# Prompt attention with scores two steps ahead: the turns issued first, then the scores, with a third probability buffer

### What does this kernel compute?

```python
def attn_prompt(q, k, v, q_idx, k_idx, w_idx):
    topk = min(TOPK_MAX, S // 4)                 # 256
    def blk(args):
        qb, qib, wb, pos = args
        sc = indexer_scores(qib, wb, k_idx)
        sc = jnp.where((key_pos[None, :] <= pos[:, None])[None], sc, -jnp.inf)
        _, idx = lax.top_k(sc, topk)
        valid = idx <= pos[None, :, None]
        return sparse_attend(qb, _gather_rows(k, idx), _gather_rows(v, idx), valid)
    ...

def sparse_attend(q, k_sel, v_sel, valid):       # 8 heads of 64, 2 key/value heads
    logits = jnp.einsum('btgrd,btkgd->btgrk', qg, k_sel) * (d ** -0.5)
    logits = jnp.where(valid[:, :, None, None, :], logits, -jnp.inf)
    p = jax.nn.softmax(logits, axis=-1)
    return jnp.einsum('btgrk,btkgd->btgrd', p, v_sel).reshape(Bsz, T, H * d)
```

### Which lines change?

In each step TensorE issues the turns of step p, then the scores of step p+2, then the product with the values of step p-1. Two steps of scores go ahead of the loop. VectorE and ScalarE take their work in the matching order: VectorE the leftover copy of the turns of p and then the logits of p+2; ScalarE the copies of the turns of p and then the exponentials of p+2, so that the exponentials of p+1 now stand ahead of the copies of p in its list. A third buffer for the probabilities (and for their maxima) is added; for it the scratch tiles of the selection move. On VectorE the four pieces of the first selection in the loop go around the logits of step 1, and the later pieces come one step earlier.

```diff
--- before.py
+++ after.py
@@ -53,10 +53,10 @@
 PASSES = 32
 HALF = PASSES // 2
 SEL_ORDER = (5, 4, 3, 2, 1, 0, 6)
-SEL_STEP = {0: ((1, 0), (1, 1)), 1: ((1, 2), (1, 3))}
+SEL_STEP = {}
 for _m in range(2, 7):
     for _k in range(4):
-        SEL_STEP[4 * _m - 6 + _k] = ((_m, _k),)
+        SEL_STEP[4 * _m - 7 + _k] = ((_m, _k),)
 
 
 ROWS = {}
@@ -468,7 +468,7 @@
         O_KV += [R(17, 1024 * n) for n in range(4)]
         O_NSP, O_ROWS = R(21), R(21, 256)
         MASK_USED = (1, 3, 4, 6)
-        O_EQ, O_CUM, O_GT, O_EQS = (R(5 + n) for n in range(4))
+        O_EQ, O_CUM, O_CUMS, O_GT, O_EQS = H(0), H(1), R(6), R(7), R(8)
         MASK_AT = 32 - 9
         O_TOKRMS = O_AT
         y_rows = o["y_prompt"].rearrange("b (t p) d -> p (b t) d", p=P)
@@ -494,7 +494,12 @@
         O_QB = R(9, 528)
         O_QI = R(9, 528 + 256)
         O_ZS, O_WM = R(23), R(23, 128)
-        O_PB = [[R(14, 1024 * (2 * t + g)) for g in range(2)] for t in range(2)]
+        O_PB = [[R(14, 1024 * (2 * t + g)) for g in range(2)] for t in range(2)] + [[R(5, 1024 * g) for g in range(2)]]
+
+        def probs_at(p, g):
+
+            return R(14, 1024 * (2 + g) + 512) if p > 15 and p % 3 == 2 else O_PB[p % 3][g]
+
         O_PTT = [[R(14, 1024 * (4 + 2 * t + g)) for g in range(2)] for t in range(2)]
         O_M1, O_RS = R(21, 800), R(23, 512)
         neg_s = S(O_NEG, 528).bitcast(BF16)
@@ -780,7 +785,7 @@
         S_SUM, S_NMX, S_RS = O_SMALL + 84, O_SMALL + 100, O_SMALL + 102
         M_RAW, M_NEED = O_SMALL + 132, O_SMALL + 140
         O_HIST, O_REJ, O_ABOVE = O_SMALL + 12, R(9), R(9, 128)
-        M_MX, M_NMX, M_SUM, M_RS, M_SMX = (O_SMALL + i for i in (148, 156, 12, 28, 36))
+        M_MX, M_NMX, M_SUM, M_RS, M_SMX = (O_SMALL + i for i in (148, 160, 12, 28, 36))
 
         ACR, XDT, BTK = ((R(2), R(2, 512)), (R(8, 512), R(8, 768)), (R(10, 256), R(10, 384)))
         ACS, LDC, DM, MM, CTS, XDD, CBM = R(2, 1028), R(2, 1032), R(3), R(3, 512), R(8), R(10), R(10, 512)
@@ -1419,7 +1424,7 @@
                             ring = Dr if g and k0 else A
                             bank = ring.open()
                             for k in range(k0, min(k0 + 4, b + 1)):
-                                mm = T(B(bank, [[1, P]], P * (k - k0)), S(O_PB[p % 2][g] + P * k, P))
+                                mm = T(B(bank, [[1, P]], P * (k - k0)), S(probs_at(p, g) + P * k, P))
                             ring.close(mm)
                     turned[p] = A.count.n, Dr.count.n
 
@@ -1460,12 +1465,13 @@
                 A.use(AB_FEW)
                 Dr.use(DB_MORE)
                 qk(0)
+                qk(1)
                 for p in range(32):
-                    if p < 31:
-                        qk(p + 1)
+                    turns(p)
                     if p % 4 == 1 and p > 4:
                         scales(p // 4 - 1)
-                    turns(p)
+                    if p < 30:
+                        qk(p + 2)
                     if p:
                         pv(p - 1)
                     if p >= MASK_AT:
@@ -1914,8 +1920,8 @@
                     if j < 6:
                         act.activation(score(j), S(O_CUM, P * (j + 3)), ACT.Copy, bias=-BIG, scale=BIG).then_inc(neg_ready, 1)
                         return
-                    step.only(act.activation(neg_s[:, 1024:1024 + NS], S(O_CUM + 1024, NS), ACT.Copy, bias=-BIG, scale=BIG))
-                    step(act.activation(neg_s[:, 0:1024].rearrange("q (r p) -> q r p", r=RUN), S(O_CUM, 1024).rearrange("q (p r) -> q r p", r=RUN),
+                    step.only(act.activation(neg_s[:, 1024:1024 + NS], S(O_CUMS + 1024, NS), ACT.Copy, bias=-BIG, scale=BIG))
+                    step(act.activation(neg_s[:, 0:1024].rearrange("q (r p) -> q r p", r=RUN), S(O_CUMS, 1024).rearrange("q (p r) -> q r p", r=RUN),
                                         ACT.Copy, bias=-BIG, scale=BIG))
                     act.sem_inc(neg_ready, 1)
 
@@ -1926,8 +1932,8 @@
                     b, i, done = PAIRS[p]
                     for g in range(2):
                         act.wait_ge(logits_ready, l * 64 + 2 * p + g + 1)
-                        x = S(O_PB[p % 2][g], P * (b + 1))
-                        act.activation(x, x, ACT.Exp, bias=S(M_NMX + 2 * (p % 2) + g, 1),
+                        x = S(probs_at(p, g), P * (b + 1))
+                        act.activation(x, x, ACT.Exp, bias=S(M_NMX + 2 * (p % 3) + g, 1),
                                        accum_out=S(M_SUM + 8 * (done % 2) + 2 * i + g, 1)).then_inc(probs_ready, 1)
 
                 def turned(p):
@@ -1944,12 +1950,13 @@
 
                 A.use(AB_FEW)
                 probs(0)
+                probs(1)
                 for p in range(32):
-                    if p % 4 == 2 and p < 24:
+                    if p % 4 == 1 and p < 24:
                         negated(p // 4 + 1)
                     turned(p)
-                    if p < 31:
-                        probs(p + 1)
+                    if p < 30:
+                        probs(p + 2)
                 A.use(AB)
                 ended(act, l, 8, wait=False)
                 for oc in range(OCT + 1):
@@ -2735,7 +2742,7 @@
 
                 def select_sample(k):
 
-                    eq, cum = S(O_EQS, TOK), S(O_CUM, TOK)
+                    eq, cum = S(O_EQS, TOK), S(O_CUMS, TOK)
                     if k == 0:
                         dve.wait_ge(neg_ready, l * 7 + 6)
                         step(dve.tensor_tensor_scan(cum, eq, eq, 0.0, ALU.add, ALU.max))
@@ -2773,11 +2780,11 @@
                         for g in range(2):
                             bank = Dr.next()
                             settle(dve)
-                            Dr.done(dve.tensor_tensor_reduce(out=S(O_PB[p % 2][g] + c0, w), in0=bank[:, 0:w], in1=mask, scale=HD ** -0.5, scalar=-3e38,
-                                                             op0=ALU.add, op1=ALU.max, accum_out=S(M_MX + 4 * (p % 2) + 2 * g + c, 1)), wait=(c0 + w == full))
+                            Dr.done(dve.tensor_tensor_reduce(out=S(probs_at(p, g) + c0, w), in0=bank[:, 0:w], in1=mask, scale=HD ** -0.5, scalar=-3e38,
+                                                             op0=ALU.add, op1=ALU.max, accum_out=S(M_MX + 4 * (p % 3) + 2 * g + c, 1)), wait=(c0 + w == full))
                     k = (full + 511) // 512
                     for g in range(2):
-                        dve.tensor_reduce(S(M_NMX + 2 * (p % 2) + g, 1), S(M_MX + 4 * (p % 2) + 2 * g, k), AX.X, ALU.max, negate=True).then_inc(logits_ready, 1)
+                        dve.tensor_reduce(S(M_NMX + 2 * (p % 3) + g, 1), S(M_MX + 4 * (p % 3) + 2 * g, k), AX.X, ALU.max, negate=True).then_inc(logits_ready, 1)
 
                 def turned(p):
                     b = PAIRS[p][0]
@@ -2813,16 +2820,20 @@
                         dve.tensor_reduce(S(S_NMX + gq, 1), S(M_SMX + 9 * gq, 9), AX.X, ALU.max, negate=True).then_inc(slog_ready, 1)
 
                 logits(0)
+                select(1, 0)
+                select(1, 1)
+                logits(1)
+                select(1, 2)
+                select(1, 3)
                 for p in range(32):
-                    if p < 31:
-                        logits(p + 1)
                     if p % 4 == 0 and p:
                         reciprocals(p // 4 - 1)
+                    turned(p)
                     if p % 4 == 1 and p > 4:
                         scales(p // 4 - 1)
-                    turned(p)
-                    if p % 4 == 1 and p > 4:
                         heads(p // 4 - 1)
+                    if p < 30:
+                        logits(p + 2)
                     for m, k in SEL_STEP.get(p, ()):
                         if m < 6:
                             select(m, k)
```

### Where does the old version spend its time?

The page is one execution under the profiler, slowest core; times in us unless marked ns, Lnnn a source line. Parts: engine busy times, 40 slices in busy tenths (PEclk is TensorE's granted clock), DMA queues, the critical chain, the costliest instruction groups (busy, mean ns, idle before and its releaser), DMA issues.

```text
span 3218.5 us, 56238 instructions
## 1 busy us (share of the span) xinstructions
PE 3014.0 (94%) x20185; PEld 2635.5 (82%) x20185; DVE 1604.0 (50%) x3493; ACT 1334.5 (41%) x2398; POOL 262.7 (8%) x334
## 2 busy tenths in 40 slices
PE   7999878889999999999989997889899999999998
PEld 5899433558999999999989963346599999999998
DVE  4565699764722322322556567986474222222234
ACT  4433688665522122122443247866564211211234
POOL 1012321011000000000000141100300000000000
PEclk8999989989999999999999998999899999999999
DMA  6622365026311111111432343620642111111124
GB/s 201 163 65 69 108 236 184 2 100 196 99 52 43 48 46 43 48 46 46 116 89 55 69 131 132 209 92 2 230 129 63 45 46 50 46 42 52 46 72 139
DMA packets 356491, 293.60 MB, mean 91 GB/s; under 512 B 85288, under 2 KB 319206, under 8 KB 356024
## 3 DMA queue, kind: packets, MB, share of 16 engines
q1 hardware_dynamic: 325036, 186.21, 19.8%
q0 software_dynamic: 31152, 104.76, 10.5%
q10 hardware_dynamic: 108, 0.11, 0.0%
HBM read 273.33 MB, written 9.78 MB: 88 GB/s over the span
## 4 chain that ended last, share of the span: by engine, by line
PE 64%; DVE 6%; issue 3%; ACT 2%; DMA 1%; POOL 0%; DVEq 0%; ACTq 0%; POOLq 0%; SPq 0%
PE bank L859 44%; PE bank L876 11%; PE bank L843 2%; DVE arena L2635 2%; PE bank L1436 1%; PE bank L1410 1%; DMA arena<-in_cache_v,page_idx 1%; PE bank L917 1%; ACT arena L1902 1%; DVE w_lo L2107 1%; PE bank L1241 0%; PE bank L1370 0%; PE bank L1499 0%; POOL arena L725 0%; ACT w_hi L1629 0%
## 5 line engine op out<-in xcount | busy, mean ns | idle before, releaser
L859 PE MATMUL bank<-h_hi,w_hi 128*128 128x352 f32 x2736 | 891.7, 326 | 11.7 <-DVE arena L2261 7.2
L859 PE MATMUL bank<-h_lo,w_hi 128*128 128x352 f32 x2736 | 880.0, 322 | 0.0
L859 PE MATMUL bank<-h_hi,w_lo 128*128 128x352 f32 x2736 | 879.2, 321 | 0.0
L2107 DVE TENSOR_TENSOR w_lo<-weights,w_hi 128x1024 fp32r<-128x1024 f32 x250 | 306.4, 1225 | 678.0 <-ACT w_hi L1629 671.5
L859 PEld LDWEIGHTS bank<-h_hi,w_hi 128*128 128x128 f32 x2736 | 515.9, 189 | 17.2 <-issue 13.7
L859 PEld LDWEIGHTS bank<-h_lo,w_hi 128*128 128x128 f32 x2736 | 516.5, 189 | 0.3
L859 PEld LDWEIGHTS bank<-h_hi,w_lo 128*128 128x128 f32 x2736 | 515.2, 188 | 0.0
L1629 ACT ACTIVATE w_hi<-weights 128x1024 fp32r<-128x1024 f32 x250 | 264.1, 1056 | 453.3 <-PE bank L859 294.6
L843 PEld LDWEIGHTS bank<-arena 128*128 128x128 f32 (+2 forms) x1717 | 199.3, 148 | 163.3 <-issue 95.3
L843 PE MATMUL bank<-arena 128*128 128x128 f32 (+2 forms) x1717 | 271.1, 290 | 46.1 <-ACT arena L1939 15.8
L876 PE MATMUL bank<-g_hi,w_hi 128*128 128x352 f32 (+2 forms) x768 | 255.7, 333 | 11.1 <-DVE arena L767 5.4
(11 more groups left out here) (396 smaller groups left out, 4369.6 us busy)
## 6 DMA issues: line engine op xcount, KB each, us to landing
arena<-in_w_ada SPq DMA_DIRECT2D x96, 512.0 KB, 4.5
weights<-in_w_down SPq DMA_DIRECT2D x48, 512.0 KB, 3.9
weights<-in_w_gate SPq DMA_DIRECT2D x44, 512.0 KB, 3.8
weights<-in_w_up SPq DMA_DIRECT2D x44, 512.0 KB, 3.8
weights<-in_w_in SPq DMA_DIRECT2D x66, 256.0 KB, 3.8
weights<-in_w_down SPq DMA_DIRECT2D x32, 448.0 KB, 3.6
weights<-in_w_out SPq DMA_DIRECT2D x96, 128.0 KB, 2.9
weights<-in_w_out SPq DMA_DIRECT2D x48, 256.0 KB, 3.1
```

Source lines behind the costliest of these rows:

```text
L859: mm = pe.matmul(bank[:, 0:TC], wt[:, w], xt[:, x], start=(k + m == 0), stop=(k == n_k - 1 and m == 2))
L2107: dve.tensor_tensor(w_lo[:, w], S(O_W + n % 2 * UNIT, UNIT), w_hi[:, w].bitcast(F32), ALU.subtract).then_inc(unit_lo, 1)
```

### How fast was the old version?

| | |
|---|---|
| device time, median of 3 runs | 3246.48 us (3241.76 to 3248.98) |
| span of the profiled execution, first to last instruction | 3218.5 us |
| TensorE busy (matmul) | 3014.0 us, 94% |
| VectorE busy | 1604.0 us, 50% |
| ScalarE busy | 1334.5 us, 41% |
| mean granted TensorE clock | 0.967 of full speed |

### Did it help?

New time over old: 1.0268, so slower.

The changed kernel took 3333.25 us (median of 4 runs, 3327.34 to 3337.4) against 3247.73 us before (4 runs): ratio of the runs 1.0268, 95% interval 1.025 to 1.0285. It is 85.5 us slower, inside the stated range.

What follows compares the result with a forecast made beforehand. TensorE was taken to set the pace, with a new loop through ScalarE's copies lengthening steps: 33 plus 12 us, about 5 back, net some 40 us per layer, 80 for both, giving 3325 us, range 3285 to 3352.

Steps and rivals of the forecast that it cites:

- Only small waits can be won: TensorE's waits per layer: 7.9 us for ScalarE's copies in 16 steps, 4.5 us for exponentials; looking further ahead wins only those.
- The loop takes 8.7 us for the largest block against 5.97, 2.2 us more in the mean of 15 steps: Block 7: copy, turns, scores, logits, exponentials 7.5 us, plus 1.2 us for maxima, accumulator reads and hand-overs; 1.5 to 2.7 more.
- Selection pieces, masks and scales in the loop add 12 us: Selection pieces ahead of the logits of step 1, and negated masks and scales falling into the loop: about 12 us more.
- the 33 us of the 15 steps: Loop's cost in the coupled steps of a layer: 2.2 us more for each of 15 steps, 33 us.
- Small blocks escape the loop, and 5 us come back there: Blocks below 4 fill only two banks and escape; there and in waits for exponentials about 5 us come back.
- The other side: Rival: copies find room between exponentials, the loop costs little, saved waits of about 8 us per layer bring 3230 us; faster 0.06.

### Why was the prediction right in its direction and size, and where it was off?

**The main cause.** The change closes a loop through three engines. It issues the scores of step p+2 only after the turns of p, and at the same time puts the exponentials of p+1 ahead of the copies of the turns of p in ScalarE's list. The turns of a large block fill three PSUM banks of a ring that has two, so the third waits for ScalarE's first copy; that waits, by its place in the list, for exponentials; these wait for logits whose scores TensorE issued only behind the turns of the step before. TensorE's wait for the copies rose from 7.9 to 47.8 us in a layer. With the copies alone put ahead of the exponentials again it was 11.2 us, with the scores alone put ahead of the turns again 7.8 us, and the times were 3264.1 and 3254.6 us against 3333.3 for the change and 3246 to 3248 before. The same swap of copies and exponentials made in the old kernel, which looks one step ahead, cost 5.0%. These runs show the cause; it is not only argued. What stays open is why the two kernels with half of the change are still 0.5 and 0.3% above the old one.

**"Only small waits can be won."** This held. With the loop cut in either way, a step of the largest block took 5.97 us, as before, since TensorE's own turns, values and scores fill it. A step of TensorE that is already full has nothing to gain from scores that are ready earlier, and no version with two steps ahead came out below the old time.

**"The loop takes 8.7 us for the largest block against 5.97, 2.2 us more in the mean of 15 steps."** The mean was near, the parts were not. Steps 3 to 15 took 7.93 us each where they had taken 5.58: 2.35 us more, 28.2 us over the 12. The three steps before took 29.5 instead of 18.1 us. There the forecast lacked a term: idle TensorE was granted less clock. In the changed kernel TensorE was busy for 0.3 us from 2208 to 2212 us, and from 2212 to 2216 us the granted clock was 0.50; in the old one it was busy for 3.5 of the 4 us from 2142 to 2146, and from 2146 to 2150 us the clock was 1.00. Over 2200 to 2220 us of the changed kernel the mean was 0.71 and over 2220 to 2240 us 0.83. Eight transposes took 1.97 us there at first, at the lower of the two levels, 1.2 GHz, and 1.09 us at the upper one, 2.4 GHz, from 2236 us on. The first two steps, with matmuls at the lower level, took 10.9 and 10.7 us, and the third, at the upper one, 7.9 us, with logits and exponentials that are already those of the next block. So 8.7 was too short for the former and too long for the latter; no step had the logits of the largest block at the upper level.

**"Selection pieces, masks and scales in the loop add 12 us."** With the 33 us of the 15 steps the forecast was 45 us. Measured in the second layer: 6.0 us more to the first copy (14.3 for 8.3, two pieces of the selection now stand ahead of the logits of step 1), 11.4 us in the first three steps and 28.2 us in the next twelve, together 45.6. How much of the 39.6 us in the steps belongs to masks and scales, and how much to the clock, was not taken apart. That 45 came out at 45.6 is luck in part: the sum had nothing for the clock, and the 12 us were not divided among their causes.

**"Small blocks escape the loop, and 5 us come back there."** They escape the long wait, but not the order of ScalarE's list, and the 5 us aren't shown. From the copies of step 15 on, TensorE waited 7.1 us in seven places for copies, where in the old kernel it had waited 0.6 us for copies and 4.1 us for exponentials. From step 15 to the end of the stage the changed kernel took 61.4 us, and the old one 54.0 us in its first profile and 64.3 us in a second. That first profiled span was 28 us below the timed median; the second profile showed the same steps but stages some 10 us longer. The tails of the second profile and of the changed kernel hold waits of several us that the traces put down to "remote", and that of the first holds none, so the 2.9 us between 64.3 and 61.4 can't be put down to the change. Against the second profile the change costs net 42.7 us in this layer and 45.4 in the other, 88 us in the traces and 85.5 in the timed runs, where 80 had been forecast. Against the first profile, on which the forecast rested, the stages would seem 108 us longer.

**The other side.** The case for a faster kernel supposed that copies find room between the exponentials. ScalarE was idle for 87.8 us waiting for logits, so there was room enough; but it took its list in order. In one turn of the loop a bank was full at about 2284.8 us and ScalarE had been idle for 3.4 us, yet it waited for the logits, ran two exponentials and began the copy at 2286.78. The Trainium skill says in "Trainium Architecture — The Big Picture", section "Inside one NeuronCore", that each engine has its own instruction stream and program counter, and that engines synchronize only through semaphores. The trace agrees.

**The third buffer.** It was added for the look-ahead, yet with two buffers the kernel took 3334.2 us, the same. In the changed order TensorE has read a buffer to the end before it issues the scores that will refill it. By the order of the program a third one is needed only where the scores go ahead of the turns; no run shows that.

### What carries over to other kernels?

Looking further ahead is a statement about every engine's list, not about one. Before reordering, write the loop out: for each entry, what the engine does just ahead of it, and what that waits for; if the path from an entry leads back to itself one step on, its length is the step wherever it is longer than the work of the busiest engine, however idle each engine looks. Things that release a scarce resource, here the copies that empty a ring of two banks, belong ahead of the work that looks ahead.

### What was not expected of the hardware?

TensorE's idleness was paid twice, since the granted clock fell with it: 0.87 over the second layer's stage in the changed kernel and 0.78 in the old kernel with the exponentials moved ahead, against 0.96 in the first trace of the old kernel and 0.90 in the second. In the old kernel with the exponentials moved the product with the values of a step took 3.54 us instead of 1.90.

Two executions of one and the same kernel differed by 10 us per stage. The longer one has waits of VectorE and ScalarE that the trace puts down to "remote", of up to 5.2 us, and the shorter none; behind them, in the second layer, TensorE's clock was about 0.5 to the end of the stage. The longer one ran on another chip than the other experiments, but such waits stand in every trace of this case except the shorter one's. In the stages they fall where the values of the past tokens are gathered by DMA. In the kernel with the scores ahead of the turns, VectorE stood 8.7 us at the end of the stage, its last matmul long done; the DMA queues from 2290 to 2314 us (queue and kind, packets, MB, share):

```profile
q0 software_dynamic: 1185, 4.33, 51.4%
q8 instruction: 1, 0.02, 0.3%
```

The Trainium skill says in "Runtime: NRT & Kernel Launch", section "Instruction fetch mechanics", that an engine fetches its instructions in 16 KiB blocks over a DMA queue of its own. The one packet of 0.02 MB on the instruction queue agrees in size. A block of instructions held up behind the gather might look like this, but no run here tests it. Against it, the first trace of the kernel before has four packets of together 0.07 MB on that queue from 2240 to 2300 us, beside the same gather, and no such wait. It stays open.
